# One ordinary iteration instead of two ahead of the seven-product iterations of two feed-forward blocks

### What is the reference?

```python
def _swiglu(x, w_gate, w_up, w_down):          # per layer
    return (silu(x @ w_gate) * (x @ w_up)) @ w_down
# x: 512 x 1024, w_gate, w_up: 1024 x 2816, w_down: 2816 x 1024
h = h + _swiglu(_rmsnorm(h, norm_ffn[layer]), w_gate[layer], w_up[layer], w_down[layer])
```

### What was edited?

Blocks one and two (`gu0`, `gu1`) make one ordinary and ten seven-product iterations; the third (`gu2`) keeps two and nine. The number of ordinary iterations becomes a property of the block (`x.pre`), the number of pairs too (`x.pairs`). With one ordinary iteration the lists of ScalarE and VectorE ahead of the seven-product part are new: all token sums come before the ordinary tile. The first pair's weights are loaded into slots of the first two ordinary units, and the two stores of `h` stand behind these loads.

```diff
-FAST = 9
-PRE = 2
+FAST = 10
 FAST_PAIRS = 2 * FAST
-PLAIN = FT // 2 - FAST
+PLAIN = (1, 1, 2)
@@ load_units
-                    for t in range(PRE):
+                    for t in range(u.count):
                         for j in range(u.body):
                             one(t, j)
                             if t == 1 and j < 2:
@@ class Fast
+                self.pre, self.pairs = PLAIN[n], FT - 2 * PLAIN[n]
@@ fast_load
-            for p in range(FAST_PAIRS):
+            for p in range(x.pairs):
                 q = p % 2
                 if p < 2:
-                    wait(sp, lo_done, u.number(PRE - 1, 2 * p + 1) + 1)
+                    wait(sp, lo_done, u.number(x.pre - 1, 2 * p + 1) + 1)
...
+                if p == 0 and u.count == 1:
+                    for part in range(2):
+                        put_by(sp, x, part)
@@ ffn_act (ScalarE)
-            tile(0, 0, raw)
-            split_hi(act, u, (1, 0))
-            split_hi(act, u, (1, 1))
-            tile(0, 1)
-            split_hi(act, u, (1, 2))
-            fast_token_hi(act, u, x, 1)
-            split_hi(act, u, (1, 3))
-            fast_token_hi(act, u, x, 2)
-            fast_hi(act, u, x, "direct", 0)
-            tile(1, 0)
-            fast_token_hi(act, u, x, 3)
-            fast_hi(act, u, x, "first", 0)
-            fast_hi(act, u, x, "last", 0)
+            if x.pre == 1:
+                for n in range(1, 4):
+                    fast_token_hi(act, u, x, n)
+                tile(0, 0, raw)
+                for group in ("direct", "first", "last"):
+                    fast_hi(act, u, x, group, 0)
+            else:
...
             fast_act(act, u, x)
@@ ffn_dve (VectorE)
+            if x.pre == 1:
+                for n in range(4):
+                    fast_token(dve, x, n)
+                fast_token_lo(dve, x, 1)
+                tile(0, 0, raw)
+                fast_token_lo(dve, x, 2)
+                fast_lo(dve, x, "direct", 0)
+                fast_sum(dve, x, 0)
+                fast_token_lo(dve, x, 3)
+                fast_lo(dve, x, "first", 0)
+                fast_lo(dve, x, "last", 0)
+            else:
...
             fast_dve(dve, u, x)
@@ ffn_pe (TensorE)
             standard_pe(pe, u, f, 0, ready, behind_first=behind_first)
-            standard_pe(pe, u, f, 1)
+            for t in range(1, x.pre):
+                standard_pe(pe, u, f, t)
             return fast_pe(pe, x)
```

More of the change, by code:

```diff
@@ L270, in build @@
         before, used = 0, [0] * 4
-        for name, count, body, ring in (("qkv", 8, 3, 3), ("o_a", 2, 4, 4), ("gu0", PLAIN, 4, 4), ("down0", 4, 6, 3),
-                                        ("qkvb", 8, 3, 3), ("o_b", 2, 4, 4), ("gu1", PLAIN, 4, 4), ("down1", 4, 6, 3),
+        for name, count, body, ring in (("qkv", 8, 3, 3), ("o_a", 2, 4, 4), ("gu0", PLAIN[0], 4, 4), ("down0", 4, 6, 3),
+                                        ("qkvb", 8, 3, 3), ("o_b", 2, 4, 4), ("gu1", PLAIN[1], 4, 4), ("down1", 4, 6, 3),
                                         ("duo", 1, len(DUO), 4), ("mix", 2, 4, 4),
-                                        ("gu2", PLAIN, 4, 4), ("down2", 4, 6, 3)):
+                                        ("gu2", PLAIN[2], 4, 4), ("down2", 4, 6, 3)):
             widths = [8, 8, 6, 8, 8, 6] if name.startswith("down") else None
@@ L291, in swap_halves @@
                 sp.dma_start(crossed[i][there:there + 32, :], tmp[i][here:here + 32, :]).then_inc(s.swapped[i], 16)
-        def ahead_of_fast(t):
-            return isinstance(t, int) and t < PRE
         def load_units(sp, at1):
@@ L314, in one @@
                     else:
-                        skipped = 4 * FAST if u.name.startswith("gu") and not ahead_of_fast(t) else 0
-                        src = u.weights[t * u.body + (u.order[j] if u.order else j) + skipped, :, :]
+                        src = u.weights[t * u.body + (u.order[j] if u.order else j), :, :]
                     sp.dma_start(raw[:, u.slot(j), 0:k * P], src).then_inc(landed[u.slot(j)], 16)
@@ L330, in load_units @@
                         if j in (0, 2):
-                            consumed(sp, x, FAST_PAIRS - 2 + j // 2)
+                            consumed(sp, x, x.pairs - 2 + j // 2)
                         one(0, j)
@@ L636, in __init__ @@
                  self.silu,
-                 self.prod) = (Since(s, before * 2 * PLAIN) for s in FeedForward.sems[:3])
+                 self.prod) = (Since(s, before * 2 * PLAIN[0]) for s in FeedForward.sems[:3])
                 self.hi, self.lo = (Since(s, before * FT) for s in FeedForward.sems[3:])
@@ L677, in split_count, with mm_count @@
             return 4 * p + {"direct": 1, "corner": 2, "first": 3, "last": 4}[group]
-        def mm_count(m, p):
+        def mm_count(m, p, pairs=None):
             if m == 4:
-                return 7 * (p + 1) + (4 if p + 1 < FAST_PAIRS else 0)
+                return 7 * (p + 1) + (4 if p + 1 != pairs else 0)
             if p == 0:
@@ L698, in fast_unit @@
         def fast_unit(u, p, n):
-            return u.weights[2 * (2 * PRE + 2 * (p // 2) + n) + p % 2, :, :]
+            return u.weights[2 * (2 * u.count + 2 * (p // 2) + n) + p % 2, :, :]
         def put_by(sp, x, part):
@@ L708, in bring_back @@
         def bring_back(sp, x, part):
-            wait(sp, x.mm, mm_count(7, FAST_PAIRS - 1))
+            wait(sp, x.mm, mm_count(7, x.pairs - 1))
             m = slice(2 * part, 2 * part + 2)
@@ L751, in fast_pool @@
             first(0)
-            for p in range(FAST_PAIRS):
+            for p in range(x.pairs):
                 last(p)
-                if p + 1 < FAST_PAIRS:
+                if p + 1 < x.pairs:
                     first(p + 1)
@@ L777, in fast_hi @@
             if p == 0:
-                act.wait_ge(mm_done, u.number(PRE - 1, {"direct": 0, "first": 1, "last": 2, "corner": 3}[group]) + 1)
+                act.wait_ge(mm_done, u.number(x.pre - 1, {"direct": 0, "first": 1, "last": 2, "corner": 3}[group]) + 1)
             elif group != "corner":
@@ L829, in fast_token_hi @@
             else:
-                act.wait_ge(mm_done, u.number(PRE - 1, 3) + 1)
+                act.wait_ge(mm_done, u.number(x.pre - 1, 3) + 1)
                 act.activation(xh[:, 0:4, HALF:S], token_part(0), ACT.Copy).then_inc(x.token_hi.sem, 1)
@@ L866, in hidden_hi @@
                 wait(act, x.prod, 2 * i + second + 1)
-                act.activation(acth[:, 2 * PRE + 2 * i + second], tmp[2 + second][:, :], ACT.Copy).then_inc(f.hi.sem, 1)
+                act.activation(acth[:, 2 * x.pre + 2 * i + second], tmp[2 + second][:, :], ACT.Copy).then_inc(f.hi.sem, 1)
             def last(p):
@@ L872, in last @@
                     second = fast_tiles(p)[1]
-                    wait(act, x.mm, mm_count(4, p))
+                    wait(act, x.mm, mm_count(4, p, x.pairs))
                     act.activation(second[:, 0:HALF], ps[:, fast_banks(p)[0], 0:HALF], ACT.Copy).then_inc(x.last.sem, 1)
             fast_token_hi(act, u, x, 0)
-            standard_silu(act, u, f, x, PRE - 1, 1)
-            for p in range(FAST_PAIRS):
-                i, final = p // 2, p == FAST_PAIRS - 1
+            standard_silu(act, u, f, x, x.pre - 1, 1)
+            for p in range(x.pairs):
+                i, final = p // 2, p == x.pairs - 1
                 first, second = fast_tiles(p)
@@ L887, in fast_act @@
                 if p % 2:
-                    wait(act, f.lo, 2 * i + 2 * PRE - 1)
+                    wait(act, f.lo, 2 * i + 2 * x.pre - 1)
                 elif i:
@@ L891, in fast_act @@
                 else:
-                    wait(act, f.prod, 2 * PRE - 1)
+                    wait(act, f.prod, 2 * x.pre - 1)
                 act.activation(first[:, 0:HALF], ps[:, bank_a, 0:HALF], ACT.Copy).then_inc(x.snap.sem, 1)
@@ L895, in fast_act @@
                     fast_hi(act, u, x, "corner", 0)
-                    standard_hidden(act, f, PRE - 1, 1)
+                    standard_hidden(act, f, x.pre - 1, 1)
                 if final:
                     wait(act, x.mm, mm_count(2, p))
-                    split_hi(act, u, (PRE, 0))
+                    split_hi(act, u, (x.pre, 0))
                 else:
@@ L905, in fast_act @@
                 if p % 2:
-                    wait(act, f.lo, 2 * i + 2 * PRE)
+                    wait(act, f.lo, 2 * i + 2 * x.pre)
                 elif i >= 2:
@@ L909, in fast_act @@
                 elif i == 1:
-                    wait(act, f.prod, 2 * PRE)
+                    wait(act, f.prod, 2 * x.pre)
                 act.activation(second[:, HALF:S], ps[:, bank_c, 0:HALF], ACT.Copy).then_inc(x.snap.sem, 1)
@@ L916, in fast_act @@
                 if final:
-                    split_hi(act, u, (PRE, 1))
+                    split_hi(act, u, (x.pre, 1))
                 else:
@@ L923, in fast_act @@
                     silu(i, 1)
[L924 to L927, removed]
+            last(x.pairs - 1)
+            wait(act, x.mm, 7 * x.pairs)
```

(90 more changed lines are left out.)

### Where does the old version spend its time?

One profiled execution on the slowest core, in us unless ns is written; L12 is line 12 of the kernel. 1 busy time (PEld: TensorE's weight loads), 2 busy tenths in 40 slices (PEclk: granted clock), 3 DMA queues, 4 the chain that ended last, 5 costly groups with the idle time before them and its releaser, 6 DMA issues.

```text
span 1903.7 us, 29122 instructions
## 1 busy us (share of the span) xinstructions
PE 1854.5 (97%) x10924; PEld 1597.7 (84%) x10924; DVE 1302.0 (68%) x1962; ACT 1036.9 (54%) x1838; POOL 228.8 (12%) x239
## 2 busy tenths in 40 slices
PE   7999999999999899999999999999999999999997
PEld 6778788999888677778999987778888779999886
DVE  5566657888666767755888856598667687777322
ACT  5556545555577544445555557665556455555322
POOL 0000020111111100001111102211111101111000
PEclk9999999999999899999999999999999999999999
DMA  4211135666565322224566655532221135666431
GB/s 141 67 66 62 38 110 150 161 153 153 177 204 194 133 89 88 88 66 143 144 151 161 159 185 182 182 106 77 73 72 56 56 128 149 166 148 152 148 98 64
DMA packets 82452, 235.29 MB, mean 124 GB/s; under 512 B 10017, under 2 KB 10529, under 8 KB 81569
## 3 DMA queue, kind: packets, MB, share of 16 engines
q1 hardware_dynamic: 57984, 176.06, 27.9%
q0 software_dynamic: 23248, 56.11, 13.6%
q10 hardware_dynamic: 1104, 1.58, 0.2%
HBM read 221.12 MB, written 8.39 MB: 121 GB/s over the span
## 4 chain that ended last, share of the span: by engine, by line
PE 54%; DVE 5%; ACT 4%; DMA 3%; issue 2%; SPq 0%; POOL 0%; DVEq 0%; ACTq 0%; POOLq 0%
PE ps L413 9%; PE ps L415 9%; PE ps L414 9%; PE ps L1030 6%; PE ps L1031 6%; PE ps L1032 6%; PE ps L2825 2%; DMA wada<-in_ada 1%; PE ps L1636 1%; DMA tmps<-in_ada 1%; DVE wlo L395 1%; PE ps L1661 1%; PE ps L1651 1%; ACT wada L1488 1%; ACT tmps L1488 1%
## 5 line engine op out<-in xcount | busy, mean ns | idle before, releaser
L395 DVE TENSOR_TENSOR wlo<-raw,whi 128x1024 fp32r<-128x1024 f32 (+1 forms) x188 | 238.1, 1271 | 108.3 <-ACT whi L384 108.2
L413 PE MATMUL ps<-xh,whi 128*128 128x512 f32 x672 | 272.2, 405 | 6.3 <-DVE wlo L395 2.8
L414 PE MATMUL ps<-xl,whi 128*128 128x512 f32 x672 | 264.0, 393 | 0.0
L415 PE MATMUL ps<-xh,wlo 128*128 128x512 f32 x672 | 263.9, 393 | 0.0
L1031 PE MATMUL ps<-xl,whi 128*128 128x256 f32 x864 | 244.5, 283 | 0.0
L1030 PE MATMUL ps<-xh,whi 128*128 128x256 f32 x864 | 244.5, 283 | 0.0
L1032 PE MATMUL ps<-xh,wlo 128*128 128x256 f32 x864 | 244.4, 283 | 0.0
L384 ACT ACTIVATE whi<-raw 128x1024 fp32r<-128x1024 f32 (+1 forms) x196 | 197.9, 1023 | 76.2 <-PE ps L415 76.2
L413 PE MATMUL ps<-acth,whi 128*128 128x512 f32 x528 | 210.8, 399 | 8.8 <-DVE wlo L395 8.7
L784 ACT ACTIVATE whi<-raw 128x1024 fp32r<-128x1024 f32 x162 | 147.5, 911 | 112.5 <-PE ps L1032 99.1
L414 PE MATMUL ps<-actl,whi 128*128 128x512 f32 x528 | 206.0, 390 | 0.0
(11 more groups left out here) (382 smaller groups left out, 3770.1 us busy)
## 6 DMA issues: line engine op xcount, KB each, us to landing
raw<-in_gu SPq DMA_DIRECT2D x78, 512.0 KB, 3.8
raw<-in_down SPq DMA_DIRECT2D x48, 512.0 KB, 4.6
raw<-in_gu SPq DMA_DIRECT2D x54, 256.0 KB, 4.4
raw<-in_gu POOLq DMA_DIRECT2D x54, 256.0 KB, 4.5
raw<-in_qkv SPq DMA_DIRECT2D x24, 512.0 KB, 4.4
wada<-in_ada POOLq DMA_DIRECT2D x24, 512.0 KB, 3.8
tmps<-in_ada POOLq DMA_DIRECT2D x24, 512.0 KB, 3.9
raw<-in_qkvb SPq DMA_DIRECT2D x24, 512.0 KB, 3.8
```

What stands on the lines that cost most here:

```text
L395: eng.tensor_tensor(wlo[:, s, 0:n], raw[:, s, 0:n], whi[:, s, 0:n].bitcast(F32), ALU.subtract).then_inc(lo_done, 1)
L413: pe.matmul(ps[:, bank], whi[:, s, w], hi[:, k0 + k], start=start and k == 0, stop=False)
L414: pe.matmul(ps[:, bank], whi[:, s, w], lo[:, k0 + k], start=False, stop=False)
L415: mm = pe.matmul(ps[:, bank], wlo[:, s, w], hi[:, k0 + k], start=False, stop=stop and k == n - 1)
```

### What were the times without the change?

| what | value |
|---|---|
| median of 3 runs | 1903.96 us (1902.36 to 1904.41) |
| profiled execution, its time | 1905.59 us |
| profiled execution, span | 1903.7 us |
| TensorE matmul busy | 1854.5 us (97%) |
| VectorE busy | 1302.0 us (68%) |
| ScalarE busy | 1036.9 us (54%) |
| granted TensorE clock, mean | 0.993 |
| TensorE in 298 to 320 us (second ordinary iteration, first block) | busy throughout |
| TensorE's wait at the start of the seven-product part | 0.4 us in the whole span |

### Did it help?

The kernel now needs 1.4% more time.

The changed kernel took 1929.88 us (median of 4, 1927.32 to 1931.27) against 1903.16 us for the kernel before beside it: ratio 1.0138, 95% interval 1.0121 to 1.0156, or 26.7 us more. The forecast was 1923.5 in 1912 to 1932. The profiled execution took 1927.32 us with a span of 1925.5 us, 21.8 us over the span of before; it is the fastest of the four, and the other three lie 2 to 4 us above it.

What follows compares the result with a forecast made beforehand. TensorE was taken to bound the feed-forward blocks, 97% of the span being matmul work. Each of two blocks loses about 11.5 us in waits and wins 1.6, about +20 us in all: 1923.5 us, range 1912 to 1932.

Steps and rivals of the forecast that it cites:

- The gain of 3.1 us: Blocks one and two: 168 256-column matmuls take 20.2 us, replacing 96 of 512 columns at 21.7; 3.1 us saved, 0.16%.
- The first group ready at about 303.4: Seam: VectorE, free at 291.7, makes token sums, remainders and ordinary tile before the first weight remainder; TensorE idles 5 us.
- The remainder of the first token half: Seam, two blocks later: last token remainder, behind the "last" group's transfer landing in 4 to 4.5 us; ready about 312.8.
- A second wait of 6.5 us: Seam: TensorE would reach the need for the last token remainder at 306.3 and wait 6.5 us until about 312.8.
- Two waits added up: Seam of each changed block: idle 5 us, then another 6.5 us; about 11.5 us lost, 1.6 won.
- A clock that falls in the gaps: TensorE's clock falling in the idle gaps would add to the loss of about 20 us; no size given.
- The strongest other side: Seam: transfers and ScalarE run ahead during the ordinary iteration, the seam stays closed, 3.1 us show: 1900.8 us.

Runs made afterwards that it cites:

- reordered kernel: Changed kernel with the same work, ScalarE's and VectorE's seam lists in the order TensorE needs the results, first two blocks only: 1915.52 us, ratio 1.0059.

### Why was the prediction right?

The forecast said slower by about 20 us with 91%, in 1912 to 1932; it took 26.7 us more, 1929.9.

**The cause.** TensorE loses at the seam between the ordinary and the seven-product part, where it waits for VectorE. With one ordinary iteration fewer, VectorE has 21.7 us less in which to make four token sums, four token remainders and the first weight groups, while the two blocks win only 3.1 us in matmuls. In the changed kernel TensorE idles 5.66 and 3.43 us in block one and 5.69 and 4.13 in block two; it reaches block two's down-projection 23.9 us later than before. With the waits filled with matmuls whose results nobody reads, so that the clock stays up and the blocks start where they did, the kernel took 1924.8 us, 20.8 over before: that is what the waits cost by themselves, less the gain. With the same work in the order in which TensorE needs it, it took 1915.5: over half of the loss, 14.4 us, was the order of the lists, clock included. With seven of VectorE's token steps also cut to 64 of 1024 columns it took 1909.9. With the second pair's steps also moved forward it took 1906.4 thinned, but 1915.6 with the whole work. So the two orders tried leave 11.5 and 12 us over before, and in the second of them 9.2 go with VectorE's work (1915.6 to 1906.4, seven steps of 1.14 us in each block). How much a still better order would win back is not shown: in the last kernel one weight remainder that TensorE waited 3.20 us for stood behind steps that it does not read from.

**Point by point.**
- *The gain of 3.1 us by the pace of the matmuls.* It held: both kernels start a 256-column matmul every 0.120 us in the steady part, 416 and 417 of them in the same 50 us, and the sum of block one (below) closes with it. It is seen in the traces alone; no variant came out below the kernel before.
- *The first group ready at about 303.4, TensorE idle 5 us.* It started at 303.74 after 5.66 us.
- *The remainder of the first token half, the last one in VectorE's list, ready at about 312.8, because it stands behind a group that waits for an accumulating transfer.* TensorE's third block of 12 matmuls, which needs it, started at 312.63. With that remainder moved ahead of the group alone the kernel took 1920.9 us, 9 us less. The transfer landed 4.0 us after its issue, inside the 4 to 4.5 assumed.
- *A second wait of 6.5 us, 11.5 us of loss in each block before the gain of 1.6.* The wait was 3.43 us. TensorE reached it at 308.99 instead of 306.3, 2.4 of these 2.7 us because the two blocks of matmuls ahead of it ran at half speed, and it started behind it at about the time forecast. Block one then adds up as 5.7 (first wait), 2.4 (half speed), 3.6 (second wait) and 1.5 (half speed behind it) less 1.6: 11.6 us instead of 9.9. Block two and the stages ahead of it lost 12.4.
- *Two waits added up.* The sum comes out right, but it hides that they are one, set by the later need: with the first wait closed alone, TensorE waited 11.53 us at the third block and the kernel took 1929.3, the same time.
- *A clock that falls in the gaps "would add to it".* This was the mis-sized term: it was named and left at zero. In the changed kernel the granted clock is 0.50 behind the waits, and keeping it up brought 3.9 us in the two blocks by the traces and 5.1 by the medians, most of the 6.4 us between the point forecast and the median; the rest is open. Part of the half-speed time is free, since it only shortens the wait that follows. The Trainium skill ("TensorE: Matmul & The Clock Gate", section "Part 1: The HAM clock gate") says that TensorE's clock has two states, an idle one of 1.2 GHz and a busy one of 2.4 GHz. The trace agrees, with 0.50 and 1.00 as the levels and starts 0.213 and 0.120 us apart.
- *The strongest other side, that ready times come earlier and 3.1 us show.* They did not: VectorE's list ran without a gap longer than 1.4 us from 290.2 to 307.1, as queued. The 2.38 us behind that were the transfer's.

### What carries over to other kernels?

When a stage is shortened, look at what hid behind it: sum the feeding engine's steps from the moment it is free to the first moment its results are needed, in the order of its list, and set that against the time that is left. Closing one wait gives nothing if a later need on the same list is the one that binds; move the latest-needed steps back and the earliest forward first, look after each move which step TensorE now waits for and what stands ahead of it on both feeding lists, and only then judge how much of the rest is the amount of work. Price each wait of a few microseconds with the clock it may lower, behind the last wait of the group.

### What did the runs show of the hardware?

- The clock fell after rather short waits, and not each time. In the reordered kernel the same wait of 2.99 us stands in both blocks. In block one the granted clock stayed at 1.00; in block two it read 0.50 behind the wait for some 6 us:

```profile
311.00:314.00 3.00, 2.32 (x19) 2.32 (x20) 2.96 (x5) 1.06 (x1) 0.85 (x1) 1.00 0.86 307
924.00:926.00 2.00, 2.00 (x11) 2.00 (x11) 1.97 (x3) 0.00 (x0) 0.85 (x1) 0.50 0.83 129
```

  In the kernel with thinned token steps a wait of 2.28 us was followed by matmuls 0.213 us apart in block one and by none in block two; with the second pair's steps moved forward as well, a wait of 1.94 us was followed by such matmuls in both blocks (granted clock 0.50 from 311.5 to 313.5). One profile of such a kernel says little of what its other runs pay.
- The reason printed for a wait can be "issue" where it is a semaphore: in the changed kernel the 3.43 us at the third block were for VectorE's remainder, which ended 0.1 us before the start, and when the first wait was closed and that was the only one the profile named it (11.53 us, "DVE xl").
- A float32 matmul with 512 columns took about 0.86 us of TensorE (each is two records, and the 12 records of six matmuls of ones start 0.429 us apart), against 0.226 us from start to start for one of the split fp32r matmuls with as many columns.
